# Expert layer of a hybrid attention block: in-place clips in PSUM, low weight parts written over the raw pieces, wide rows summed by TensorE, next rows transposed among the down products

**Profile.** One profiled execution on the slowest core, in us unless ns is written; L12 is line 12 of the kernel. 1 busy time (PEld: TensorE's weight loads), 2 busy tenths in 40 slices (PEclk: granted clock), 3 DMA queues, 4 the chain that ended last, 5 costly groups with the idle time before them and its releaser, 6 DMA issues.

```text
span 2626.3 us, 30840 instructions
## 1 busy us (share of the span) xinstructions
PE 2235.0 (85%) x9820; PEld 1678.6 (64%) x9821; DVE 1853.3 (71%) x1909; ACT 1190.2 (45%) x1393; POOL 918.3 (35%) x419
## 2 busy tenths in 40 slices
PE   5699999989958899889888899889999889898840
PEld 2466566654436688668666787668877678787630
DVE  1166655664457777987898877877777877878866
ACT  0023332321114655655666655665555665555630
POOL 0211112200243433444345334443344443434434
PEclk9799999988968999889988999899999999999975
DMA  9101112132435776886887866787677787767848
GB/s 348 48 9 49 48 58 73 45 114 89 160 104 208 262 243 240 284 279 233 298 284 280 303 231 248 262 283 246 230 241 249 267 290 240 267 228 253 285 160 297
DMA packets 253913, 547.31 MB, mean 208 GB/s; under 512 B 17084, under 2 KB 17388, under 8 KB 252728
## 3 DMA queue, kind: packets, MB, share of 16 engines
q1 hardware_dynamic: 231512, 478.89, 52.5%
q0 software_dynamic: 15200, 42.83, 4.9%
q10 hardware_dynamic: 7168, 25.17, 2.5%
HBM read 504.84 MB, written 42.00 MB: 208 GB/s over the span
## 4 chain that ended last, share of the span: by engine, by line
PE 50%; DVE 21%; issue 16%; ACT 5%; DMA 4%; POOL 2%; DVEq 1%; SPq 0%; ACTq 0%; POOLq 0%
PE pj L2034 7%; DVE w_lo L1495 7%; PE pj L2035 7%; PE pj L2036 7%; PE pj L1690 6%; DMA rows<-rows_dram,slot_main 2%; ACT w_hi L937 2%; PE gb L2039 2%; PE gb L2040 2%; PE sa L2039 2%; PE sa L2040 2%; PE s_b L2040 2%; PE s_b L2039 2%; PE pj L1852 2%; PE pj L1670 1%
## 5 line engine op out<-in xcount | busy, mean ns | idle before, releaser
L713 POOL TENSOR_TENSOR w_lo<-raw,w_hi 128x2048 fp32r<-128x2048 f32 x128 | 616.7, 4818 | 991.0 <-ACT w_hi L937 991.0
L937 ACT CAST w_hi<-raw 128x2048 fp32r<-128x2048 f32 x384 | 730.1, 1912 | 175.0 <-PE sa L2040 51.6
L1495 DVE TENSOR_TENSOR w_lo<-raw,w_hi 128x2048 fp32r<-128x2048 f32 x256 | 592.2, 2319 | 134.7 <-ACT w_hi L937 134.7
L2034 PE MATMUL pj<-w_hi,xT 128*128 128x512 f32 x1024 | 411.8, 402 | 0.0
L2035 PE MATMUL pj<-w_hi,xT 128*128 128x512 f32 x1024 | 410.5, 401 | 0.0
L2036 PE MATMUL pj<-w_lo,xT 128*128 128x512 f32 x1024 | 410.0, 400 | 0.0
L2034 PE MATMUL pj<-w_hi,actT 128*128 128x512 f32 x512 | 216.2, 422 | 28.7 <-DVE arT L1554 28.7
L2035 PEld LDWEIGHTS pj<-w_hi,xT 128*128 128x128 f32 x1024 | 200.4, 196 | 43.8
L2034 PEld LDWEIGHTS pj<-w_hi,xT 128*128 128x128 f32 x1024 | 200.7, 196 | 42.2
L2036 PEld LDWEIGHTS pj<-w_lo,xT 128*128 128x128 f32 x1024 | 199.5, 195 | 43.2
L1547 DVE SCALAR_TENSOR_TENSOR av_sb<-u_sb,sg_sb 128x1024 f32<-128x1024 f32 x64 | 221.0, 3454 | 2.2
(11 more groups left out here) (323 smaller groups left out, 3641.3 us busy)
## 6 DMA issues: line engine op xcount, KB each, us to landing
raw<-in_w_gate SPq DMA_DIRECT2D x128, 1024.0 KB, 5.5
raw<-in_w_up SPq DMA_DIRECT2D x128, 1024.0 KB, 5.2
raw<-in_w_down SPq DMA_DIRECT2D x128, 1024.0 KB, 7.9
rows_dram<-y_out ACTq DMA_DIRECT2D x32, 512.0 KB, 6.0
ada_late<-in_w_ada SPq DMA_DIRECT2D x7, 2048.0 KB
ada<-in_w_ada SPq DMA_DIRECT2D x5, 2048.0 KB
w_in_sb<-in_w_in SPq DMA_DIRECT2D x1, 9280.0 KB, 29.4
rows_dram<-y_out ACTq DMA_DIRECT2D x32, 256.0 KB, 6.8
```

Source lines behind the costliest of these rows:

```text
L713: nc.gpsimd.tensor_tensor(w_lo[ci % NHL][:], raw[ci % NRAW][:], w_hi[ci % NHL][:].bitcast(F32), ALU.subtract).then_inc(lo_pool, 1)
L937: nc.scalar.copy(w_hi[ci % NHL][:], raw[ci % NRAW][:]).then_inc(hi_ready, 1)
L1495: nc.vector.tensor_tensor(w_lo[ci % NHL][:], raw[ci % NRAW][:], w_hi[ci % NHL][:].bitcast(F32), ALU.subtract).then_inc(lo_dve, 1)
L2034: nc.tensor.matmul(main[:], moved[:, k, 0, :], hi, start=False, stop=False)
```

**Timings so far.**

| | us |
|---|---|
| median of 3 runs | 2625.54 (2621.51 to 2627.14) |
| profiled execution | 2628.04, span 2626.3 |
| first products of the experts | from 799.2 in the span |
| last products of the experts, then row sums to the end | to about 2536, then 91 |
| busy in the span: PE, DVE, ACT, POOL | 2235.0, 1853.3, 1190.2, 918.3 |
| granted TensorE clock, mean | 0.913 of full |
| experts: wide, narrow | 13 (26 bias products into a rest bank for gate, two each), 19 |
| two narrow experts in a row | the `arT` low part of the second half starts at 1337.17, 1385.33 and 1433.52: 48.2 each |
| DMA in the span | 547.31 MB, mean 208 GB/s |

**Task.**

```python
x = x + g1 * y
h = rms_norm(x, norm2_g[l]) * (1.0 + sc2) + sh2
x = x + g2 * routed_experts(h, ...)
...
def expert_block(args):
    tok, e = args
    xb = xt[tok]
    g = xb @ w_gate[e] + b_gate[e]
    u = xb @ w_up[e] + b_up[e]
    g = jnp.minimum(g, SWIGLU_LIMIT)
    u = jnp.clip(u, -SWIGLU_LIMIT, SWIGLU_LIMIT)
    act = g * jax.nn.sigmoid(SWIGLU_ALPHA * g) * (u + 1.0)
    return act @ w_down[e] + b_down[e]
```

**Modification.**

- Clips of gate and up write back into their PSUM bank; the multiplications that follow read that bank. Main and rest rows go as separate instructions. The SBUF tiles `g_sb` and `u_sb` are gone.
- A low part overwrites its raw piece. There are 12 such pieces, 6 high buffers (before: 6 raw, 4 high, 4 low).
- GpSimd takes low parts 1, 2 and 8 of each expert, not 1, 7, 9 and 11; VectorE takes nine.
- For gate and up of wide experts, TensorE adds the upper half of the rest bank to the lower by one product of the copied half with a shifted identity (`sum_rest`); in narrow ones it only raises the semaphore.
- The next expert's rest rows are transposed ahead of piece 9, its main rows around the transposes of the second activations; `select` is ScalarE's, and the queues' orders are new.
- The first four high parts of the first expert are taken before the slots are known, the bias loads are earlier, and `g2` is kept in place.

```diff
-LEAD = 3
+NW, NHI = 12, 6
+EARLY_HI = 4
...
 ACOLS = 512
 NA = 6 * D // ACOLS
...
         sg_sb = sb(part_d, "sg_sb", [P, 2, WCOLS])
         av_sb = sb(part_d, "av_sb", [P, 2, WCOLS])
         actT = sb(part_d, "actT", [P, KT, 2, P], F32R)
         arT = sb(part_d, "arT", [P, KT, 2, CAP2], F32R)
+        raw_d = ExitStack()
+        raw_late = [sb(raw_d, f"raw{i}", [P, KH, WCOLS]) for i in range(NW - 1, NW // 2 - 1, -1)]
+        raw_d.close()
+        lo_late = [sb(part_d, f"w_lo{i}", [P, KH, WCOLS], F32R) for i in range(NW - 1, NW // 2 - 1, -1)]
+        hi_late = sb(part_d, "w_hi5", [P, KH, WCOLS], F32R)
         start_d = ExitStack()
         b_raw = sb(start_d, "b_raw", [P, 3, WCOLS])
         start_d.close()
-        w_hi, w_lo = [[sb(part_d, f"{n}{i}", [P, KH, WCOLS], F32R) for i in reversed(range(NHL))][::-1]
-                      for n in ("w_hi", "w_lo")]
-        raw = [sb(part_d, f"raw{i}", [P, KH, WCOLS]) for i in range(NRAW)]
+        w_hi = [sb(part_d, f"w_hi{i}", [P, KH, WCOLS], F32R) for i in range(NHI - 2, -1, -1)][::-1] + [hi_late]
+        raw_d = ExitStack()
+        raw = [sb(raw_d, f"raw{i}", [P, KH, WCOLS]) for i in range(NW // 2 - 1, -1, -1)][::-1] + raw_late[::-1]
+        raw_d.close()
+        w_lo = [sb(part_d, f"w_lo{i}", [P, KH, WCOLS], F32R) for i in range(NW // 2 - 1, -1, -1)][::-1] + lo_late[::-1]
         part_d.close()
         part_e = ExitStack()
         rows = [sb(part_e, f"rows{i}", [P, D]) for i in range(NROWS)]
@@ -381,20 +393,21 @@
 
         bias_loaded, bias_high, bias_ready = sem("bias_loaded"), sem("bias_high"), sem("bias_ready")
         pick_ready, sel_ready = sem("pick_ready"), sem("sel_ready")
-        raw_loaded = [sem(f"raw_loaded{i}") for i in range(NRAW)]
+        w_loaded = [sem(f"w_loaded{i}") for i in range(NHI)]
         hi_ready, lo_dve, lo_pool = sem("hi_ready"), sem("lo_dve"), sem("lo_pool")
         ids_loaded, x_gathered = sem("ids_loaded"), sem("x_gathered")
...
 
         block = ctx.enter_context(nc.Block())
...
 
                 which, blk, kh = ORDER[ci]
-                s = ci % NRAW
-                g = b * NCH + ci - NRAW + 1
-                if not (isinstance(g, int) and g <= 0):
-                    wait_split(sp, b, ci - NRAW, g)
+                s, before = ci % NHI, ci // NHI
+                wait(sp, w_loaded[s], (b * 2 + before) * 16)
+                if not isinstance(b, int):
+                    apart(sp)
+                    sp.wait_ge(chunk_done, b * NCH + ci - NW + 1)
+                    apart(sp)
                 src = w_of[which]
                 src = src[bass.ds(e, 1)].rearrange("a (k p) n -> p (a k) n", p=P)
-                sp.dma_start(raw[s][:], src[:, kh * KH:(kh + 1) * KH, blk * WCOLS:(blk + 1) * WCOLS]
-                             ).then_inc(raw_loaded[s], 16)
-
-            def wait_split(eng, b, ci, g):
-
-                eng.wait_ge(hi_ready, g)
-                apart(eng)
-                bb, cc = (b, ci) if ci >= 0 else (b - 1, ci + NCH)
-                on_pool = sum(1 for x in range(cc + 1) if x in POOL_CHUNKS)
-                pool_count = bb * len(POOL_CHUNKS) + on_pool
-                dve_count = bb * (NCH - len(POOL_CHUNKS)) + (cc + 1 - on_pool)
-                if cc in POOL_CHUNKS:
...
@@ -710,9 +713,9 @@
                 load_ids(b + 1)
                 for i, ci in enumerate(POOL_CHUNKS):
                     pool.wait_ge(hi_ready, b * NCH + ci + 1)
-                    nc.gpsimd.tensor_tensor(w_lo[ci % NHL][:], raw[ci % NRAW][:], w_hi[ci % NHL][:].bitcast(F32),
+                    nc.gpsimd.tensor_tensor(w_lo[ci][:], raw[ci][:], w_hi[ci % NHI][:].bitcast(F32),
                                             ALU.subtract).then_inc(lo_pool, 1)
-                    if i == 0:
+                    if i == 1:
                         gather(b + 1)
 
 
@@ -927,42 +930,58 @@
             exp_top(NT - 1)
 
 
+            def high_part(b, ci):
+
+                act.wait_ge(w_loaded[ci % NHI], (b * 2 + ci // NHI) * 16 + 16)
+                if ci >= NHI or not isinstance(b, int):
+                    act.wait_ge(chunk_done, b * NCH + ci - NHI + 1)
+                nc.scalar.copy(w_hi[ci % NHI][:], raw[ci][:]).then_inc(hi_ready, 1)
+
+            for ci in range(EARLY_HI):
+                high_part(0, ci)
...
-                wait(act, unfolded, b * 6 + i - 1)
-                nc.scalar.copy(fold[0:CAP2, i % 2, :], (gb, sa, s_b)[i % 3][CAP2:P, :]).then_inc(folded, 1)
-
-            def sigmoid(b, blk):
-
-                act.wait_ge(g_ready, b * 2 + blk + 1)
-                wait(act, av_ready, b * 2 + blk)
-                nc.scalar.activation(sg_sb[:], g_sb[:], ACT.Sigmoid, scale=ALPHA).then_inc(sig_ready, 1)
+                wait(act, rest_done, b * 4 + i - 1)
+                nc.scalar.copy(fold[CAP2:P, i % 2, :], (gb, sa, s_b)[i % 3][CAP2:P, :]).then_inc(rest_copied, 1)
+
+            def copy_down(b, blk):
+
+                act.wait_ge(chunk_done, b * NCH + BLOCK_END[4 + blk])
+                wait(act, y_rest, b * 2)
+                nc.scalar.copy(fold_down[0:CAP2, blk, :], (sa, s_b)[blk][CAP2:P, :]).then_inc(down_copied, 1)
+
+            def sigmoid_main(b, blk):
+
+                act.wait_ge(g_main, b * 2 + blk + 1)
+                wait(act, av_main, b * 2 + blk)
+                nc.scalar.activation(sg_sb[:, 0, :], (pj0, pj2)[blk][:], ACT.Sigmoid, scale=ALPHA).then_inc(sig_main, 1)
+
+            def sigmoid_rest(b, blk):
+
...
             n_blocks = act.value_load(blocks[0:1, 0:1], min_val=NE, max_val=NE + MAXOV)
 
             def first_part(b, before=None):
 
                 if before is not None:
-                    fold_rest(before, 5)
+                    copy_down(before, 1)
                     take_y(before, 1)
-                high_part(b, 3)
-                high_part(b, 4)
+                high_part(b, 5)
                 if before is not None:
                     store_rows(before)
-                fold_rest(b, 0)
-                high_part(b, 5)
-                sigmoid(b, 0)
                 high_part(b, 6)
-                fold_rest(b, 1)
+                sigmoid_main(b, 0)
+                copy_rest(b, 0)
                 high_part(b, 7)
+                sigmoid_rest(b, 0)
                 high_part(b, 8)
+                copy_rest(b, 1)
+                high_part(b, 9)
+                high_part(b, 10)
                 act_high(b, 0, False)
-                fold_rest(b, 2)
-                high_part(b, 9)
+                sigmoid_main(b, 1)
+                copy_rest(b, 2)
+                high_part(b, 11)
+
+            def last_part(b, then, more):
+
                 act_high(b, 0, True)
-                sigmoid(b, 1)
-                high_part(b, 10)
-                fold_rest(b, 3)
-                high_part(b, 11)
-
-            def last_part(b, then, more):
-
+                sigmoid_rest(b, 1)
...
 
             def store_rows(b):
                 act.wait_ge(y_main, b * 2 + 2)
-                act.wait_ge(unfolded, b * 6 + 6)
-                act.dma_start(rows_dram[bass.ds(b * CAP, P), :], y_out[:, 0, :]).then_inc(rows_stored, 16)
-                act.dma_start(rows_dram[bass.ds(b * CAP + P, CAP2), :], y_out[0:CAP2, 1, :]).then_inc(rows_stored, 16)
+                act.wait_ge(y_rest, b * 2 + 2)
+                act.dma_start(rows_dram[bass.ds(b * CAP, P), :], y_out[:]).then_inc(rows_stored, 16)
...
+                nc.vector.tensor_tensor(w_lo[ci][:], raw[ci][:], w_hi[ci % NHI][:].bitcast(F32),
                                         ALU.subtract).then_inc(lo_dve, 1)
 
             def x_low(b, q):
 
...
-                nc.vector.tensor_scalar(g_sb[:, 0, :], main[:], LIMIT, None, ALU.min)
-                dve.wait_ge(folded, b * 6 + i + 1)
-                nc.vector.tensor_tensor(rest[0:CAP2, :], rest[0:CAP2, :], fold[0:CAP2, i % 2, :],
-                                        ALU.add).then_inc(unfolded, 1)
-                dve.wait_ge(unfolded, b * 6 + i + 1)
-                nc.vector.tensor_scalar(g_sb[0:CAP2, 1, :], rest[0:CAP2, :], LIMIT, None, ALU.min).then_inc(g_ready, 1)
-
-            def gated(b, blk):
-
-                dve.wait_ge(sig_ready, b * 2 + blk + 1)
-                nc.vector.tensor_tensor(sg_sb[:], g_sb[:], sg_sb[:], ALU.mult).then_inc(gs_ready, 1)
-
-            def take_up(b, blk):
-
-                i = 2 * blk + 1
-                main, rest = (pj1, pj0)[blk], (sa, gb)[blk]
-                dve.wait_ge(chunk_done, b * NCH + BLOCK_END[i])
-                nc.vector.tensor_scalar(u_sb[:, 0, :], main[:], LIMIT, -LIMIT, ALU.min, ALU.max)
-                dve.wait_ge(folded, b * 6 + i + 1)
-                nc.vector.tensor_tensor(rest[0:CAP2, :], rest[0:CAP2, :], fold[0:CAP2, i % 2, :],
-                                        ALU.add).then_inc(unfolded, 1)
-                dve.wait_ge(unfolded, b * 6 + i + 1)
-                nc.vector.tensor_scalar(u_sb[0:CAP2, 1, :], rest[0:CAP2, :], LIMIT, -LIMIT, ALU.min,
```

(212 more changed lines are left out.)

169 lines of the change are left out of this document (73 added, 96 removed).

**Outcome.** Run time went up by 6.0%.

The changed kernel took 2780.66 us in the median (2780.08 to 2781.85), the kernel before 2625.1 us. The ratio is 1.0595 with a 95% interval of 1.0576 to 1.0613. The profiled execution took 2780.08 us, its span is 2778.4 us.

What follows compares the result with a forecast made beforehand. TensorE was to bound wide experts and DMA narrow ones at 43 us: 95 us off 19 narrow experts, some 35 elsewhere, 12 back for row sums, together about 120 less, 2505 us, 8 times in 10 between 2445 and 2575.

Steps and rivals of the forecast that it cites:

- the first of the sum: TensorE's waits before activation transposes (122.8 us) and down products (25.6 us): removing 148 us in 28 experts gives about 150 us.
- two pieces' products: In TensorE's order, two products' worth of work moves between av_sb and the transposes; no separate size given.
- Some 30 us: TensorE's matmuls behind each stop run at the lower clock; restored clock was to give some 30 us more.
- the mechanism: VectorE's operations on SBUF alone wait for GpSimd's; PSUM operands for gate and up avoid that (3.57 us against 0.68).
- the forecast's own way to a slower kernel: VectorE's nine low parts queue behind GpSimd's, delaying pieces: 2 us in each of 32 experts, 2690 us; chance of slower 0.07.
- The floor of 43 us: Narrow experts meet DMA: 12.6 MB weights and 1.6 MB rows at about 350 GB/s at most, 41 us, say 43.
- The rest rows' sum: TensorE's row sums in wide experts add about 0.9 us to each of 13, 12 us back.

**Why the prediction was wrong.**

The change was forecast to take 120 us off, because VectorE's operations on gate and up would no longer wait for GpSimd and TensorE would no longer wait for them. It added 155 us.

**The main cause is the order of two queues.** ScalarE casts each piece of the weights to its high part, and VectorE subtracts that from the piece to get the low part. The new orders let a sigmoid on ScalarE wait for a clip that stands in VectorE's queue behind a low part, which itself may need the high part that ScalarE has just made; and the next high part stands behind that sigmoid. High parts 7, 8 and 11 of an expert and 0 of the next stand so. VectorE's waits for high parts rose from 107 us in 28 experts to 405 in 27, and ScalarE's waits for clips from 31 to 364. With these four high parts moved ahead of their sigmoids in ScalarE's queue, and nothing else, the changed kernel took 2559.82 us and not 2780.66: 221 us, more than the whole loss. One half of the pattern, made in one place of the kernel before by exchanging a clip with the low part behind it, alone cost 50 us (2674.4 against 2624.85): there the sigmoid waited longer, but VectorE didn't wait more for high parts. What each of the four places costs was not tried one by one. The Trainium skill's page "TensorE: Matmul & The Clock Gate", section "Architectural detail: the array is 16× 32×32, not 1× 128×128", states that the queues of ScalarE and VectorE are strict first-in, first-out. The traces agree: while a sigmoid waited 2.97 us in the changed kernel, and 4.27 us in the kernel before with the exchange, ScalarE started nothing that stood behind it.

**The step that failed** is the first of the sum: 148 us of TensorE's waits were taken off (entered, for a floor set by transfers, as 95 us in the narrow experts and 35 elsewhere) because their cause, a 3.57 us operation, became two of 0.68 us. But how long TensorE waits depends also on when that operation gets its turn in VectorE's queue. The operations did become short (`av_sb` on 128 rows takes 0.69 us), yet TensorE's waits came to 222 us in 27 experts, where they were 148 in 28, now before the transposes (129 us) and the first down products (93 us). The forecast compared durations and never walked through both new queues side by side. It also counted on two pieces' products moved in between `av_sb` and its transposes. The diff doesn't do that for the main rows, whose transposes stand behind pieces 5 and 9 in both kernels; only the transposes of the first half's rest rows went behind one more piece.

**The clock went the wrong way for the same reason.** Some 30 us were to come back as the stops shrank. They grew, and the mean granted clock of the narrow experts fell from 0.92 to 0.87 of full; in the expert with the lowest it fell from 0.93 to 0.83, and the same number of matmuls was busy 44.7 us and not 40.0. Over all 19 narrow experts 2.2 of the 7.3 us that each lost are longer busy time of TensorE, and 5.1 are idle time. With the four high parts earlier the mean clock is 0.96.

**GpSimd: the mechanism was right, its removal only half so.** Operations on gate and up with a PSUM operand no longer wait for GpSimd, as forecast: they took 0.67 to 0.69 us while its subtraction ran. But two-operand subtractions on SBUF remain, nine per expert, and they took waits over: a low part took 2.77 us on average, 2.29 when GpSimd had next to nothing to do, and one of 4.26 us ended 2.15 us after GpSimd's. The Trainium skill's page "SBUF — State Buffer", section "Who interferes with whom", states that a VectorE instruction with two SBUF inputs contends with a GpSimd instruction that reads SBUF, and that one with at most one SBUF input, outside the 2-port perf modes, doesn't; these rows agree. This was the forecast's own way to a slower kernel, at 2 us per expert. It is real but not the main cause. By an estimate from durations VectorE lost about 245 us behind GpSimd before the change and about 140 after, so the change made this loss smaller. With GpSimd subtracting only 16 of 512 columns (and TensorE multiplying by the high part in place of its three low parts) the changed kernel took 2704.15 us, 77 us less and still 79 above the kernel before. The new division of pieces alone, put in the kernel before, cost 36 us.

**The floor of 43 us came out as a number, and no run shows its cause.** A narrow expert was to be held by its transfers at about 43 us. With the four high parts earlier and GpSimd's part cut as above it took 42.6 to 43.1 us, at 332 GB/s and 0.92 busy. But the profile names no transfer there as what an instruction waited for: in two such experts TensorE waited 8.7 us for VectorE, and the queue that issues the transfers waited 67 us for TensorE to free buffers. The forecast also took 48.2 us as the length of every narrow expert; their mean was 50.2.

**The rest rows' sum was under-sized, in fewer places.** 0.9 us was forecast for the four products in each of 13 wide experts, 12 us. Without them a wide expert behind a wide one, of which there are five, took 1.36 us less, and it had lost 2.0; the remaining 0.7 us stays open. The kernel took 7.4 us less, in a single execution. The wide experts lost 19 us in all.

With the four high parts earlier the change is worth 65 us: 2559.82 against 2624.83 for the kernel before, ratio 0.9752. Which of its parts gives that was not tried one by one.

**What to carry to other kernels.**

Where two engines pass results back and forth in fixed queues, write both queues beside each other and follow the waits: if A's next independent piece stands behind something that needs B, and B's answer stands behind A's last piece, they take turns, however short the operations are. Let the producer run one piece ahead, or put the short answer before the long piece; here four moved instructions were worth 221 us. Two waits of like size that name each other as releaser (405 us of VectorE for ScalarE, 364 us of ScalarE for VectorE), with both engines far from full (62% and 44% of the span), were the mark of it here.

**What the runs showed of the hardware.**

A VectorE subtraction of 128x2048 values from two SBUF tiles takes 2.29 us alone and up to 4.62 us in a narrow expert of the changed kernel while GpSimd's subtraction (4.6 us) runs; operations of 128x512 with an operand in PSUM took 0.67 to 0.70 us throughout. Writing the clip in place in PSUM costs no more than writing it to SBUF (0.69 and 0.68 us).
